# Moving the y sums and the decay broadcasts of an SSD mixer to other places of a software-pipelined step

**Profile.** One profiled execution on the slowest core, in us unless ns is written; L12 is line 12 of the kernel. 1 busy time (PEld: TensorE's weight loads), 2 busy tenths in 40 slices (PEclk: granted clock), 3 DMA queues, 4 the chain that ended last, 5 costly groups with the idle time before them and its releaser, 6 DMA issues.

```text
span 2411.8 us, 38019 instructions; the slowest of 8 cores (2402.7 to 2411.8 us)
## 1 busy us (share of the span) xinstructions
PE 2249.0 (93%) x13170; PEld 1103.0 (46%) x13170; DVE 1076.8 (45%) x2060; ACT 958.9 (40%) x1729; POOL 645.1 (27%) x664
## 2 busy tenths in 40 slices
PE   6999999998999999999999988898986999999996
PEld 2444444444444444434555444454543555445553
DVE  2121477777722412145221467777776423422134
ACT  3110477888321311145110267777773311311124
POOL 2001145554210000022000127777662100000003
PEclk9999899999999999999999989999987999999998
DMA  9846323342676754667634716787768764443422
GB/s 153 110 64 77 88 27 43 38 51 38 79 90 121 105 71 65 88 138 153 125 52 63 130 54 135 146 162 143 152 157 155 104 117 70 71 70 53 71 45 79
DMA packets 246697, 226.42 MB, mean 94 GB/s; under 512 B 50832, under 2 KB 213104, under 8 KB 246384
## 3 DMA queue, kind: packets, MB, share of 16 engines
q0 software_dynamic: 207248, 139.78, 44.9%
q1 hardware_dynamic: 39264, 84.22, 11.3%
HBM read 323.58 MB, written 40.15 MB: 151 GB/s over the span
## 4 chain that ended last, share of the span: by engine, by line
PE 76%; DVE 8%; ACT 7%; issue 5%; DMA 1%; POOL 1%; SPq 0%; DVEq 0%; ACTq 0%; POOLq 0%
PE bank L363 76%; DVE sb_xn L1210 1%; DVE sb_arena L1396 1%; DVE sb_arena L1372 1%; ACT sb_arena L930 1%; DMA sb_arena<-xT 1%; DVE sb_arena L1210 1%; ACT sb_arena L985 1%; ACT sb_arena L884 1%; ACT sb_arena L807 1%; DVE sb_arena L1325 1%; ACT sb_arena L892 1%; ACT sb_arena L958 1%; DMA sb_arena<-pool 1%; POOL sb_arena L1720 1%
## 5 line engine op out<-in xcount | busy, mean ns | idle before, releaser
L363 PE MATMUL bank<-sb_xn,sb_wsl 128*128 128x512 bf16 (+1 forms) x5232 | 1035.4, 353 | 27.2 <-ACT sb_arena L1028 11.8
L363 PEld LDWEIGHTS bank<-sb_xn,sb_wsl 128*128 128x128 bf16 x5232 | 472.4, 99 | 531.7 <-issue 69.8
L363 PE MATMUL bank<-sb_arena 128*128 128x512 bf16 (+6 forms) x3432 | 527.2, 302 | 73.7 <-ACT sb_arena L985 23.0
L363 PE MATMUL bank<-sb_arena,sb_wsl 128*128 128x512 bf16 (+1 forms) x2096 | 406.0, 349 | 1.1 <-DVE sb_arena L1587 0.9
L363 PEld LDWEIGHTS bank<-sb_arena 128*128 128x128 bf16 (+2 forms) x3432 | 253.6, 100 | 317.3 <-issue 120.9
L1220 DVE TENSOR_TENSOR sb_arena<-bank,sb_arena 128x512 bf16<-128x512 f32 (+1 forms) x220 | 134.2, 611 | 479.7 <-PE bank L363 477.1
L828 ACT ACTIVATE sb_arena<-bank 128x512 f32<-128x512 f32 (+1 forms) x220 | 117.0, 533 | 505.5 <-PE bank L363 474.6
L363 PEld LDWEIGHTS bank<-sb_arena,sb_wsl 128*128 128x128 bf16 x2096 | 190.5, 99 | 200.6 <-issue 3.6
L363 PE MATMUL bank<-sb_xn,sb_arena 128*128 128x512 bf16 (+1 forms) x1168 | 225.9, 349 | 1.7 <-DVE sb_xn L1210 1.5
L807 ACT ACTIVATE sb_arena<-sb_arena 128x512 bf16<-128x512 f32 (+1 forms) x200 | 100.3, 556 | 287.3 <-DVE sb_arena L1232 220.3
L1232 DVE SCALAR_TENSOR_TENSOR sb_arena<-bank,sb_arena 128x512 f32<-128x512 f32 (+1 forms) x80 | 48.9, 611 | 244.8 <-PE bank L363 244.8
(11 more groups left out here) (152 smaller groups left out, 1937.4 us busy)
## 6 DMA issues: line engine op xcount, KB each, us to landing
sb_wsl<-w_gu POOLq DMA_DIRECT2D x25, 1024.0 KB, 17.5
sb_wsl<-w_in POOLq DMA_DIRECT2D x48, 512.0 KB, 12.2
sb_arena<-ssm SPq DMA_DIRECT2D x32, 512.0 KB, 6.8
o_ssm_s<-sb_arena SPq DMA_DIRECT2D x32, 512.0 KB, 7.2
sb_arena<-w_gu POOLq DMA_DIRECT2D x13, 1024.0 KB, 14.5
sb_wsl<-w_d POOLq DMA_DIRECT2D x9, 1024.0 KB, 11.6
sb_wsl<-w_in POOLq DMA_DIRECT2D x32, 256.0 KB, 12.7
hscr<-sb_arena SPq DMA_DIRECT2D x4, 2048.0 KB, 9.8
```

Of the source, the lines that this page charges most:

```text
L363: return e.matmul(out, l, r, start=start, stop=stop)
```

**Starting point.**

| | before |
|---|---|
| time, median of 3 runs (lowest to highest) | 2463.14 us (2412.59 to 2730.72) |
| the profiled execution, its time / its span | 2413.32 us / 2411.8 us |
| spans of the 8 cores | 2402.7 to 2411.8 us |
| mean granted clock of the cores | 0.970 to 0.976 |
| busy: TensorE, VectorE, ScalarE, GpSimd | 93%, 45%, 40%, 27% |
| 434.10 to 453.67 us, one step of the first SSD stage | 19.57 us; TensorE 18.40 busy, VectorE 14.19, ScalarE 15.86, GpSimd 13.75 |
| 453.67 to 473.23 us, the next step | 19.56 us; TensorE 18.39, VectorE 14.19, ScalarE 15.86, GpSimd 7.92 |
| 310 to 650 us (first SSD stage) | TensorE 317.50 of 340 us busy, clock 0.98 |
| 1400 to 1800 us (second SSD stage) | TensorE 358.35 of 400 us busy, clock 0.97 |
| 1603.2 to 1607.5 us, behind a wait of TensorE of 1.63 us | granted clock 0.61 |

**Task.**

```
proj = u @ w_in                                  # z, x, B, C, dt, ...
xbc = silu(conv_b + sum(ext[:, k:k + l] * conv_w[k] for k in range(4)))
a_cs = cumsum(dt * A, axis=2)                    # inside a chunk
decay = exp(where(causal, a_cs_q - a_cs_s, -inf))
w_in = (C B^T) * decay * dt
y_diag = w_in @ x                                # "y inside a chunk"
st = B^T @ ((decay_s * dt) * x);  h = chunk_decay * h + st
y_off = (C @ h_prev) * exp(a_cs)                 # from the chunks before
y = (y_diag + y_off + d_skip * xs) * silu(z)
y = rmsnorm of each group of 256 channels
```

**Change tried.** No arithmetic is changed. TensorE and VectorE: y inside the chunk and the D skip (`y_sum`, `y_inside`) are done one step earlier, at the end of the step in which the weights were made and ahead of the next unit's convolutions; only the part from the carried state stays at the start of the following step (`y_before`, `y_out`). The decay broadcasts and the additions of the mask (`decay`) move one step ahead too, in between the last two projections; the group norm's sum goes ahead of projection 4. ScalarE: the exponentials of the decay come first in the step, the squares ahead of the copies to token order. GpSimd: the masks (`lbm`) go around the gating instead of behind it.

```diff
--- before.py
+++ after.py
@@ -550,6 +550,10 @@
                     pe.wait_ge(dve_done, ('W', u, 2 * pr + ee))
                     i = mm(p[64 * ee:64 * ee + 64, cs], k.x_tm[:, c * 2 + pr, ee, :], k.W[:, 2 * pr + ee, cs])
             i.then_inc(mm_done.up(('y', u, pr)), 1)
+
+    def y_before(un):
+        u = un.u
+        xc = k.xc[un.i % 2]
         for pr in range(2):
             p = k.take(pe, ('yo', u, pr), k.narrow)
             pe.wait_ge(act_done, ('ST16', u))
@@ -618,18 +622,13 @@
             if i == 2 and sb.s:
                 dt_turn(sb, sb.parts[2])
             if u2:
-                y_sum(u2)
+                y_before(u2)
             if s2:
                 y_sum_s(s2)
             if u1:
-                decay(u1, (0, 1))
-            if un:
-                proj(un, (0,))
-            if u1:
-                decay(u1, (2, 3))
                 decay_pair(u1, (0, 1))
             if un:
-                proj(un, (1,))
+                proj(un, (0, 1))
             if s0:
                 proj(s0, (0, 1))
             if s1:
@@ -658,12 +657,14 @@
                 y_state(s1, 0)
             if s2:
                 y_state(s2, 2)
-            if un:
-                proj(un, (4,))
             if u2:
                 group_norm(u2, k.narrow)
             if s3:
                 group_norm(s3, k.narrow if i < 18 else (7,))
+            if un:
+                proj(un, (4,))
+            if un and i:
+                decay(un, (0, 1))
             if un:
                 proj(un, (5,))
             if s0:
@@ -671,14 +672,20 @@
             if i == 0:
                 dt_sum(sb, sb.parts[1])
                 dt_turn(sb, sb.parts[0])
+            if un and i:
+                decay(un, (2, 3))
             if s1:
                 y_state(s1, 1)
             if s2:
                 y_state(s2, 3)
+            if u1:
+                y_sum(u1)
             if un:
                 conv(un)
             if s0:
                 conv_s(s0)
+            if i == 0:
+                decay(un, (0, 1, 2, 3))
             if i == 16 and sb.first:
                 pool_v(sb, 3, k.dense)
 
@@ -1040,6 +1047,7 @@
             if i == 2 and sb.s:
                 dt_three(sb, sb.parts[2])
             if u1:
+                decay_w(u1)
                 decay_e(u1)
             if s1:
                 decay_e(s1)
@@ -1047,18 +1055,15 @@
                 pre(un, (0, 1))
             if s0:
                 pre(s0, (0, 1))
+            if u2:
+                square(u2)
             if u1:
                 to_tokens(u1)
             if s1:
                 to_tokens_s(s1)
-            if u1:
-                decay_w(u1)
-            if s1:
                 decay_w(s1)
             if i == 17 and sb.first:
                 pool_v(sb, 2)
-            if u2:
-                square(u2)
             if un:
                 pre(un, (2, 3))
             if s0:
@@ -1274,7 +1279,7 @@
         e.tensor_copy(k.tm[:, part.c0:part.c0 + nch, :, :], k.of(('tm', c))[:, 0:nch * 64].rearrange("p (c j h) -> p c j h", c=nch, j=2)).then_inc(
             dve_done.up(('tm', c), ('out', ('tm', c))), 1)
 
-    def y_out(un):
+    def y_inside(un):
         u, n, g = un.u, un.n, un.g
         if un.i:
             dve.wait_ge(dve_done, ('y_all', un.sb.units[un.i - 1].u, 1))
@@ -1285,6 +1290,9 @@
             dve.wait_ge(mm_done, ('y', u, j))
             e.scalar_tensor_tensor(k.y2[:, j, 0:n], xc[:, j, 0:n], vcol('dskip', 2 * g + j), k.of(('y', u, j))[:, 0:n], ALU.mult, ALU.add).then_inc(
                 dve_done.up(('yd', u, j), ('out', ('y', u, j))), 1)
+
+    def y_out(un):
+        u, n = un.u, un.n
         for j in range(2):
             dve.wait_ge(mm_done, ('yo', u, j))
             dve.wait_ge(act_done, ('epm', u, j))
@@ -1489,14 +1497,11 @@
                 dt_two(sb, sb.parts[2])
             if u2:
                 y_out(u2)
-            if u1:
-                decay(u1)
+                y_add(u2)
             if s1:
                 decay(s1)
             if i == 1:
                 dt_one(sb, sb.parts[1])
-            if u2:
-                y_add(u2)
             if u1:
                 weigh(u1)
             if s1:
@@ -1517,10 +1522,14 @@
                 sample_states(s2, 2)
             if i == 17 and sb.first:
                 pool_stage(sb, 3)
+            if un:
+                decay(un)
             if u2:
                 group_norm(u2)
             if s3:
                 group_norm(s3)
+            if u1:
+                y_inside(u1)
             if s1:
                 sample_states(s1, 1)
             if s2:
@@ -1696,7 +1705,7 @@
                 pool.wait_ge(mm_done, ('epm', (1, g - 1, 2)))
         e.tensor_copy(k.sel2[0:96, :, :], k.sel[:, 4 * g:4 * g + 4].unsqueeze(2).to_broadcast([96, 4, 64])).then_inc(pool_done.up(('sel2', sb.s, g)), 1)
 
-    def lbm(un):
+    def lbm(un, rs=(0, 1, 2, 3)):
         u, n, nch, g = un.u, un.n, un.nch, un.g
         c0 = un.part.c0
         pool.wait_ge(dve_done, ('tm', (un.sb.s, c0)))
@@ -1706,7 +1715,7 @@
             e.tensor_tensor(k.lbs[:, :, :], k.fars[:, :].unsqueeze(1).to_broadcast([128, 4, 128]),
                             k.tm[:, c0, 0, 4 * g:4 * g + 4].unsqueeze(2).to_broadcast([128, 4, 128]), ALU.add).then_inc(pool_done.up(('lbm', u)), 1)
             return
-        for r in range(4):
+        for r in rs:
             if un.i:
                 pool.wait_ge(act_done, ('dec', un.sb.units[un.i - 1].u, r))
             e.tensor_tensor(k.lbm[:, r, 0:n].rearrange("p (c q) -> p c q", c=nch), k.farp[:, :].unsqueeze(1).to_broadcast([128, nch, 128]),
@@ -1779,20 +1788,22 @@
             if i == 16 and s == 0:
                 pool.wait_ge(mm_done, ('conv', (0, 7, 1), 3))
                 e.tensor_copy(k.tail16[:, 7, :, :], k.pre16[:, :, 512:515]).then_inc(pool_done.up(('tailsave', (0, 7, 1))), 1)
+            if un and un.p == 0 and i:
+                diag(sb, un.g)
             if s1:
                 lbm(s1)
-            if un and un.p == 0 and i:
-                diag(sb, un.g)
+            if un:
+                lbm(un, (0, 1))
             if u2:
                 gate_y(u2)
+            if un:
+                lbm(un, (2, 3))
             if s1:
                 mask_b(s1, 0)
                 sample_states(s1, 0)
             if s2:
                 mask_b(s2, 2)
                 sample_states(s2, 2)
-            if un:
-                lbm(un)
             if s1:
                 mask_b(s1, 1)
                 sample_states(s1, 1)
```

**Outcome.** Slower: a run takes 2.6% more time than it did.

| | before | after |
|---|---|---|
| time, median (lowest to highest) | 2438.37 us of 4 runs (2412.59 to 2730.72) | 2477.88 us of 4 runs (2475.3 to 2752.13) |
| ratio after / before | | 1.0265, 95% interval 1.0235 to 1.0295 |
| the profiled execution, its time | 2413.32 us | 2479.82 us |
| first copy of x to last, first SSD stage (all cores) | 292.0 to 294.5 us | 329.3 to 332.7 us |
| the same, second SSD stage | 386.7 to 390.2 us | 411.3 to 414.7 us |

Medians of a handful of runs hold a few executions in which one die ran at a lower clock; the ratio leaves those out, and the stage lengths leave out cores that were granted about 0.81 of the clock over a part of the stage. The change makes the kernel 2.65% slower, some 64 us on 2413. The stage lengths are counted from the first to the last of ScalarE's sixteen copies of x in a stage (L889 before, L896 after).

What follows compares the result with a forecast made beforehand. It took TensorE, running almost without a break, to bound both SSD stages; +30 us in the first and +15 in the second made +45 on 2413, about 2460 us, range 2400 to 2520.

Steps and rivals of the forecast that it cites:

- The gain: First stage, inside the convolutions: TensorE's wait for a PSUM bank held by ScalarE's gate activation should go, at most 1.2 us a step.
- The relay: State matmuls: masks and diagonals delay gating, then squares, copy of x and weighing; TensorE waits 2.2 to 3.8 us.
- The half clock: TensorE after such waits: a clock at half speed could add 20 us more, not counted in the +45.
- +30 us for 15 steps: First stage: a step of 19.6 us becomes 20.5 to 22, about +30 us for 15 steps.
- The cover: Ahead of the state matmuls: about 1.7 us of matmuls move away, so TensorE arrives 8.7 us after the convolutions, not 10.5.
- The second stage: Second SSD stage: sample tokens' matmuls lengthen the way to the states, so half the first stage's loss, +15 us.
- The bank of the second y tile: At the second y tile: VectorE's later weights, states and mask additions hold its bank for about 0.5 us more.
- the chances: Whole kernel: faster by over 2% 0.04, within 2% 0.48, slower by over 2% 0.48.

**Why the prediction was right in its mechanism and too low in its size.**

The main cause of the slowdown is the order on ScalarE: the squares of the group norm ahead of the copy of x. The copy, VectorE's weighing behind it and the state matmuls behind that then wait for a chain through GpSimd. With the squares alone put back behind the copy, the changed kernel ran as fast as the kernel before (ratio 1.001, interval 0.996 to 1.006, against 1.0265 with them ahead). With the squares alone moved ahead in the kernel before, it took 2468.6 us, where the kernel before takes 2409 to 2420.

Point by point:

- The gain was foreseen and came. The wait inside the convolutions, 16.2 us in the first stage before, is 0 after. With the squares put back and GpSimd's gating ahead of its masks and diagonals, the first stage's pair of steps falls from 39.1 to 37.3 us.
- The relay was foreseen and came: masks and diagonals ahead of the gating, squares ahead of the copy, state matmuls late. Waits of 2.2 us in one kind of step and 3.8 in the other were forecast; 1.79 and 3.89 were measured.
- The half clock was named, as 20 us more, and left out of the sum. That is the step that failed. Behind each wait of 3.89 us the granted clock fell to 0.64 over 4.1 us, a mean of stretches at the upper level of 2.4 and the lower of 1.2 GHz, and eight matmuls took 3.38 us instead of 1.89. Behind the waits of 1.79 us it stayed at 1.00, though behind one of 1.63 us in the kernel before it had fallen to 0.61: the length of the wait alone doesn't settle it. The Trainium skill, "TensorE: Matmul & The Clock Gate", section "What's actually happening", says that a gate lets only a part of the pulses through depending on how busy the engine has been; the trace agrees in kind, with the 0.64 and the 1.00. Over the first stage the granted clock was 0.95 instead of 0.98, over the second 0.95 instead of 0.97; from these means and the stages' lengths (332.6 and 294.4 us, 414.7 and 390.1 us) I estimate about 11 and 9 us, as if TensorE had been busy throughout: together what had been left out. The first stage lost 36 to 39 us where 30 were forecast.
- A slip in the forecast's sum: its own terms (waits of 2.2 and 3.8, a bank held for 0.5 a step, less 1.2 a step of the old wait) make a pair of steps 43.7 us out of 39.1, and it wrote 20.5 and 22, which is 42.5; its +30 us for 15 steps lies between what the two give (35 and 25). Measured were 44.25: the waits 0.3 smaller than forecast, the bank 0.3 instead of 1.0, and some 1.6 of half clock that no term stood for. The cover taken away by moving matmuls was 1.5 us (10.3 us from the convolutions to the state matmuls before, 8.8 without the wait after), not 1.7.
- The second stage was mis-sized. It was counted at half of the first because the sample tokens lengthen TensorE's way to the states: +15 us. It lost 23 to 28. Of its steps about half were indeed covered: those took 25.2 us, where they had taken 24.8 to 26.8. But each of the others took 29.0 instead of 25.4, more than a step of the first stage lost on average (2.6). With the squares moved ahead in the kernel before, the second stage lost 25 to 29 us, most of it in every second step too (28.4 instead of 25.4), so the same cause works there. The bank of the second y tile, named in the forecast with 0.5 us a step, was a small matter: in the first stage TensorE waited some 0.3 us for VectorE in every second step, at a broadcast.
- A collision was missed. The additions of the two parts of y, moved forward, now run beside GpSimd's diagonal build in every second step. Their mean rose from 681 to 1158 ns over the kernel, and with the gating ahead of the build it fell back to 689. By itself this cost no time that shows: with the squares put back alone the mean was 1200 ns, and the kernel ran as fast as before.
- The point itself, 2460 us, was the sum +45 on the profiled 2413 us, where +64 was measured. Held against the quoted median of 2463 us instead of the 2413 it was added to, it read as no change, and the chances were split evenly between no change and slower. A wait of 2 to 4 us in each of some thirty steps, with a row of this very kernel at granted clock 0.61 behind a shorter one, was reason to put the clock's share into the sum and more weight on slower.

GpSimd's order made the greater part of the waits of the first stage but did little harm once ScalarE's copy didn't stand behind the squares: putting the gating first, in one run, brought 34 to 38 of the 64 us, putting the squares back alone brought all. The gain of moving y and the broadcasts is small even without the squares' harm: 6 to 9 us in the first stage, of which up to 4 go again in the second, and no difference in the time that the runs can tell (ratio 1.001).

**What to carry to other kernels.**

Before moving an operation ahead in one engine's queue, ask what it waits for, through how many engines, and what stands behind it in that queue that a bottleneck engine needs; here a 1.2 us operation passed on 2 to 4 us of another engine's delay in every step. When matmuls are moved away from in front of a consumer, the consumer's data must come earlier by the same amount: the spare time at the state matmuls was 0.4 us, and 1.5 us of cover were taken away. And a periodic wait of TensorE should be priced with the matmuls behind it at the lower clock, wherever the profile of the kernel already has such a row.

**What the runs showed of the hardware.**

Two of VectorE's element-wise operations, both with their two inputs in SBUF, took far longer where GpSimd worked in SBUF at the same time. In the kernel after, the two additions of the parts of y in a step with a diagonal build took (ns, min/median/max, first and last start):

```profile
L1306 DVE TENSOR_TENSOR sb_arena<-sb_arena x2: 1533/2168/2802, 457.6 to 460.4; 128x512 f32<-128x512 f32 x2
```

The first ran from 457.6 to 460.4, the build from 456.27 to 459.88: it ended 0.5 us behind the build's end, and in the kernel before such an addition takes 0.68 us. The 128x256 product of the sample tokens took 3.64 us instead of 0.42 beside such a build, and ended 0.3 us behind it. VectorE's two additions with an operand in a PSUM bank, at the start of the same build, kept their time (L1299, 1.28 us for both). The Trainium skill, "SBUF — State Buffer", section "SBUF: two separate sides", has the two engines share a pair of ports under an exclusive lock that a GpSimd operation, or a VectorE one with two SBUF inputs, holds to its end; by that rule an operation that begins inside the other's ends behind it, and both rows agree. So it matters where the operands of VectorE's work lie when it is moved next to a long GpSimd operation.
